# Hybrid decoder trunk on eight cores: the head's seven transfers of x and sw put on two queues in turn

### What is the reference?

```python
D_MODEL, BATCH, SEQ, DEPTH = 1024, 1, 512, 1

def reference(x, norm_g, w_in, ...):
    h = rms_norm(x, norm_g[l])
    z = h @ w_in[l]
    aq, ak, av, ag, bq, bkv, bbg, bg, cu, cg, mg = jnp.split(z, split_at, axis=-1)
    # A) differential attention on aq, ak, av; gate ag
    ya = (oa * jax.nn.silu(ag)) @ w_branch[l, 0]
    # B) sparse attention: compressed, selected and sliding window; keys and values from bkv
    yb = (ob * jax.nn.silu(bg)) @ w_branch[l, 1]
    # C) trailing means over 2/4/8/16 positions of cu
    yc = (oc * jax.nn.silu(cg)) @ w_branch[l, 2]
    g = jax.nn.sigmoid(mg.reshape(Bn, S, N_BRANCH, D))
    merged = g[:, :, 0] * ya + g[:, :, 1] * yb + g[:, :, 2] * yc
    return x + merged @ w_out[l]
```

### What does the change do?

ScalarE issues sw 0, pair 2 and pairs 4 and 5 on its own queue, ahead of its table load; SyncE issues x 0, pair 1, pair 3 and pairs 6 and 7, and then goes on as before.

```diff
+        def xw_part(eng, i):
+            a, b = PARTS[i]
+            lo, hi = NHEAD + a * 2 * SEQ, NHEAD + b * 2 * SEQ
+            dst = xw_sb[:, lo:hi] if a < 4 else ring[:, 5 + (a - 4) // 2, :]
+            eng.dma_start(dst, xw_in[:, lo:hi]).then_inc(xw_loaded[i], 16)
+
         @block.sync
         def _(sp):
-            def xw_part(i):
-                a, b = PARTS[i]
-                if i == 0:
-                    sp.dma_start(xw_sb[:, 0:NHEAD + SEQ], xw_in[:, 0:NHEAD + SEQ]).then_inc(xw_loaded[0], 16)
-                    sp.dma_start(xw_sb[:, NHEAD + SEQ:NHEAD + 2 * SEQ], xw_in[:, NHEAD + SEQ:NHEAD + 2 * SEQ]).then_inc(sw0_loaded, 16)
-                    return
-                lo = 0 if a == 0 else NHEAD + a * 2 * SEQ
-                hi = NHEAD + b * 2 * SEQ
-                dst = xw_sb[:, lo:hi] if a < 4 else ring[:, 5 + (a - 4) // 2, :]
-                sp.dma_start(dst, xw_in[:, lo:hi]).then_inc(xw_loaded[i], 16)
-
-            for i in range(len(PARTS)):
-                xw_part(i)
+            sp.dma_start(xw_sb[:, 0:NHEAD + SEQ], xw_in[:, 0:NHEAD + SEQ]).then_inc(xw_loaded[0], 16)
+            for i in (1, 3, 5):
+                xw_part(sp, i)
             sp.dma_start(misc[:, :], misc_in).then_inc(misc_done, 16)
...
         @block.scalar
         def _(act):
             link = linker(act, act_link)
+            act.dma_start(xw_sb[:, NHEAD + SEQ:NHEAD + 2 * SEQ], xw_in[:, NHEAD + SEQ:NHEAD + 2 * SEQ]).then_inc(sw0_loaded, 16)
+            for i in (2, 4):
+                xw_part(act, i)
             act.wait_ge(pool_first, 1)
             link(act.activation(warm[:, :], warm[:, :], ACT.Exp))
```

### What does the profiler show before the change?

One profiled execution on the slowest core, in us unless ns is written; L12 is line 12 of the kernel. 1 busy time (PEld: TensorE's weight loads), 2 busy tenths in 40 slices (PEclk: granted clock), 3 DMA queues, 4 the chain that ended last, 5 costly groups with the idle time before them and its releaser, 6 DMA issues.

```text
span 183.0 us, 3631 instructions; the slowest of 8 cores (181.0 to 183.0 us)
## 1 busy us (share of the span) xinstructions
PE 175.3 (96%) x1150; PEld 121.5 (66%) x1152; DVE 92.2 (50%) x185; ACT 70.1 (38%) x157; POOL 44.0 (24%) x52
## 2 busy tenths in 40 slices
PE   6999999989999999999999999999999999799892
PEld 6978877767686776887575465459454888744461
DVE  0357798468759855476205966773435000124401
ACT  3278940487164383482008341444071132000000
POOL 5100002553475997023004760001000000010000
PEclk9999999999999999999999999999999999999999
DMA  5899999999999999996677999999999999999602
GB/s 111 225 289 313 333 327 332 347 317 333 335 304 321 292 347 339 333 333 235 233 249 231 281 338 249 326 340 321 336 353 328 342 349 315 344 333 347 253 4 57
DMA packets 8402, 53.51 MB, mean 292 GB/s; under 512 B 960, under 2 KB 1216, under 8 KB 2368
## 3 DMA queue, kind: packets, MB, share of 16 engines
q1 hardware_dynamic: 7936, 52.62, 88.3%
q10 hardware_dynamic: 448, 0.66, 1.3%
HBM read 53.01 MB, written 0.26 MB: 291 GB/s over the span
## 4 chain that ended last, share of the span: by engine, by line
PE 61%; DMA 29%; SPq 4%; DVE 2%; issue 1%; ACT 0%; DVEq 0%; ACTq 0%
DMA ring<-wst 16%; DMA home_kv<-wst 13%; PE PS L1262 9%; PE PS L1213 7%; PE PS L1266 7%; PE PS L1268 6%; PE PS L1267 6%; PE PS L1274 4%; PE PS L1218 4%; PE PS L1229 4%; PE PS L1450 2%; PE PS L1418 2%; PE PS L1223 2%; PE PS L1245 2%; PE PS L1256 2%
## 5 line engine op out<-in xcount | busy, mean ns | idle before, releaser
L1262 PE MATMUL PS<-ring,ho 128*64 128x512 f32 x88 | 20.4, 596 | 0.0
L603 POOL TENSOR_TENSOR st<-st,half_pow 128x4 f32<-128x4 f32 (+2 forms) x11 | 14.5, 1317 | 1.6
L1436 PE MATMUL PS<-WT,home_h 128*128 128x256 f32 x64 | 14.1, 380 | 0.4 <-issue 0.4
L1069 DVE TENSOR_REDUCE st<-PS 128x1 f32<-128x512 f32 x12 | 8.3, 688 | 10.9 <-PE PS L1388 8.1
L602 POOL TENSOR_SCALAR st<-st 128x4 f32<-128x4 f32 (+2 forms) x11 | 4.0, 368 | 39.7 <-DVE st L984 22.6
L1436 PEld LDWEIGHTS PS<-WT,home_h 128*128 128x128 f32 x64 | 12.1, 190 | 2.2 <-issue 0.6
L618 POOL TENSOR_TENSOR U<-U,half_pow 128x80 f32<-128x80 f32 x1 | 13.3, 13299 | 0.2 <-POOL K L649 0.2
L1213 PE MATMUL PS<-ring,ho 128*64 128x256 f32 x112 | 12.9, 381 | 0.1
L1266 PE MATMUL PS<-kv_hi,hT_hi 128*128 128x512 f32 x32 | 13.0, 407 | 0.0
L1268 PE MATMUL PS<-kv_hi,hT_lo 128*128 128x512 f32 x32 | 12.7, 395 | 0.0
L1267 PE MATMUL PS<-kv_lo,hT_hi 128*128 128x512 f32 x32 | 12.6, 395 | 0.0
(11 more groups left out here) (254 smaller groups left out, 342.9 us busy)
## 6 DMA issues: line engine op xcount, KB each, us to landing
ring<-wst SPq DMA_DIRECT2D x34, 1024.0 KB, 17.9
home_h<-wst SPq DMA_DIRECT2D x3, 1024.0 KB, 10.8
home_bq<-bqw SPq DMA_DIRECT2D x2, 1072.0 KB, 21.5
ring<-xw SPq DMA_DIRECT2D x2, 1024.0 KB, 15.0
home_kv<-wst SPq DMA_DIRECT2D x2, 1024.0 KB, 25.5
home_ka<-wst SPq DMA_DIRECT2D x2, 1024.0 KB, 33.3
xw_sb<-xw SPq DMA_DIRECT2D x3, 512.0 KB, 9.1
X<-wst SPq DMA_DIRECT2D x1, 1024.0 KB, 11.6
```

Of the source, the lines that this page charges most:

```text
L603: return pool.tensor_tensor(dst, dst, half_pow[0:dst.shape[0], :].broadcast_to(list(dst.shape)), ALU.pow)
L1262: ins = pe.matmul(bank[rows_(n), :], ho[:, k, HALO:QH], w[:, o:o + BW], start=k == 0, stop=k == NK - 1)
L1436: ins = pe.matmul(PS[:, a, i * AH * Q:(i + 1) * AH * Q], x_, WT[:, t, :, :].rearrange("p h q -> p (h q)"), start=t == 0, stop=t == NT - 1)
```

### How long did it take before?

| | us |
|---|---|
| median of 3 runs | 183.23 (183.06 to 183.26) |
| the profiled execution | 184.58, its span 183.0 |
| spans of the 8 cores | 181.0 to 183.0 |
| TensorE busy | 175.3 (96%) |
| VectorE busy | 92.2 (50%) |
| ScalarE busy | 70.1 (38%) |
| DMA | 53.51 MB, mean 292 GB/s |

### Did it help?

Change in run time: +1.5%.

With the change the kernel takes 186.06 us (median of 3 runs, 185.87 to 186.13) against 183.23 us: 1.0154 times as long, 95% interval 1.0127 to 1.0182, so 2.8 us slower, where 0.7 us was forecast and 184.9 us was the end of the range. The profiled execution took 186.06 us with a longest span of 184.4 us (core 5); the spans of the cores run from 181.7 to 184.4 us.

What follows compares the result with a forecast made beforehand. TensorE, busy almost without a break, was taken as the bound, delayed only by the second tile pair's landing: 183.2 + 1.2 (late second step) - 0.6 (absorbed by a later wait) = 183.9 us, range 182.6 to 184.9.

Steps and rivals of the forecast that it cites:

- the delay of the second step: TensorE's second step at the start, waiting for x 1 and sw 1: begins about 1.2 us late, everything behind follows without slack.
- What was given back: TensorE's 0.6 us wait at the first cmp tile takes up 0.6 us of the delay; the remaining 0.6 us is kept.
- The sum itself: Whole kernel: 183.2 + 1.2 - 0.6 = 183.9 us.
- The bound by bytes: Start: about 0.5 MB more moved by the second pair's completion, 1.7 us at 296 GB/s; second queue fills 0.45 us at most.
- The rival: Start: two queues bring x 1 and the stream earlier, 0.6 us wait and most of 0.23 us gap go; 182.5 us; faster 0.24.
- the three issues that SyncE saves: Start: three issues, about 0.4 us each, move from SyncE to ScalarE, which idles there; no bytes move.

### Why was the prediction wrong?

**The direction held, and half of the mechanism.** The forecast was slower, because a needed transfer would share the DMA engines with one that is needed later. The change made the kernel 1.0154 times as long (1.0127 to 1.0182), 2.8 us, where 0.7 us was forecast.

**The main cause.** The seven transfers of x and sw (x 0 and sw 0 each by itself, then the later pairs) are used in order, and on one queue they land in order. Split over two queues they move side by side, and x 0, the first of all, which everything waits for, lands late on one core of each neighbouring pair. On the slowest core x 0 landed 6.0 us after its issue instead of 4.3, TensorE stood idle for 2.0 us, its clock fell, and its second step began at 13.61 us instead of 10.38. That core's span grew from 181.0 to 184.4 us. The first 4 us brought no more bytes for it: neighbouring cores together got 303 to 324 GB/s from 1 to 5 us with the change and 304 to 321 without it. Moving one transfer is enough: with sw 0 alone on the second queue the kernel took 1.0173 of the time before (1.0132 to 1.0214), and x 0 landed up to 6.6 us after its issue. Two more kernels show what a worse order costs, with a fall of the clock behind it: with the whole change but sw 0 put back, so that the third pair landed before sw 0 and the second, 1.0413; with only the third and the fifth and sixth pairs on the second queue, issued after x 0 had landed, 1.0412, since the third pair then took 12.5 us to land and TensorE idled 5.6 us for it.

**Company and an uneven split.** Over the eight cores x 0 took a mean of 4.9 us to land instead of 3.9. It was 6.0 to 6.1 us on four cores and 3.6 to 4.3 on their neighbours, no later than the 3.3 to 4.3 of before. So it is not the company alone that sets the time of the slowest core, but the company served unevenly between neighbours. No run separates the two, and what picks the core stays open.

**The step that failed: only the second pair was counted as delayed.** The forecast let x 0 and sw 0 land as before, without a reason given, and put the delay of the second step at 1.2 us, all of it from the second pair. It was 3.2 us on the slowest core: 1.7 us because the first step began late behind x 0, and 1.5 us because it then ran slowly. The second pair was late as well (10.0 us after its issue instead of 6.6), but TensorE did not wait for it there. An estimate: on this core the copy of x 1 (of the second pair) ended at 12.83 us, and on core 5 of the kernel with more warm-up the second step followed the end of that copy by 0.25 us, so the second pair alone would have allowed 13.1 us, 2.7 us late. With sw 0 alone moved, the second pair came in time and the late first step alone set the second (11.8 to 12.5 us, and 14.25 us where the clock fell). With the whole change and five more warm-up matmuls, which kept the clock full, both delays were equally long on the slowest core (13.23 us).

**The clock was left out.** Behind the idle 2.0 us the granted clock fell: a mean of 0.66 of full speed from 10 to 14 us, which is 1.2 GHz for part of the stretch and 2.4 GHz for the rest, and groups of 1.9 us instead of 1.1. In the change this is in part hidden, as the second pair was late as well: by the estimate above some 0.5 us of the 1.5 is left (13.61 against 13.1). With the clock kept at 1.0 by more warm-up the kernel still took 1.0131 (1.0097 to 1.0164) of the time before. With sw 0 alone moved, where the second pair was not late, the core whose clock fell was 1.8 us and more behind the late cores whose clock did not.

**What was given back was wrong as well.** The forecast took 0.6 us off, for a wait on the weights' stream at 38 us. It was read from core 0 of a profiled execution whose 184.58 us was 1.35 us over the median. With the change the other seven cores passed their delay at the fourth of the eight steps with x and sw on to their span within 0.2 us (core 5: 3.33 and 3.4 us; core 4: 0.82 and 0.8). Only core 0 absorbed some (2.47 and 0.7 us), and the slowest core sets the time. The sum itself holds up to rounding: 183.23 + 1.25 - 0.6 is 183.88.

**The bound by bytes was right for the pair of cores, not for the core.** The forecast's 1.7 us for the second pair took each core's own rate as fixed. With the change the cores of each of the four pairs parted: one got 183 to 201 GB/s from 1 to 5 us, the other 112 to 124, where before the spread was 138 to 178. The copy of the second pair began a mean of 1.24 us later than before over the eight cores, about the 1.2 us that the forecast had for the second step, but 2.0 to 2.9 us later on cores 0, 2, 5 and 6, and at most 0.8 us on the other four, two of which had it earlier than before. The slowest core sets the time, not the mean.

**The rival had a true premise.** It said that the slow start is that of a single queue and that two queues fill it. From 5 to 7 us they do: each pair of cores got 386 to 470 GB/s with the change and 210 to 274 without. Yet it bought no time, since by 14 us only 1 to 3% more had moved, and x 0 and the second pair were not the ones that came sooner. The Trainium skill, in DMA: Bandwidth & Descriptors, section Issuing engines are not separate DMA queues, says that starting DMAs from several engines saves only the sequencer's time to initiate them, since all run on the same 16 DMA engines. The trace agrees with that over 1 to 5 us and nearly over 1 to 14 us, and differs from it from 5 to 7 us.

**What was rightly dismissed.** The forecast gave the three issues that SyncE saves no worth. SyncE's later issues come 1.3 us earlier on the slowest core (`misc` at 3.76 instead of 5.04 us); that bought nothing, as forecast: `misc` landed 19.0 us after its issue instead of 17.0.

### What carries over to other kernels?

When transfers are consumed in a fixed order and the DMA engines are the limit, one queue in that order is the schedule to beat: here a second queue added 1 to 3% of bytes by 14 us and took from the transfer that is needed first. If a second queue is used at all, ask of each transfer on it what it moves ahead of, and of each left behind what now moves beside it, from the first byte on. Read what a delay costs on every core, not on the one that the page shows, and look at the granted clock behind every gap that a delay opens.

### What did the runs show of the hardware that was not expected?

- With two queues started together, one core of each neighbouring pair was served well before the other: x 0 landed 3.6 to 4.3 us after its issue on cores 1, 3, 4 and 7 and 6.0 to 6.1 us on cores 0, 2, 5 and 6, with the sum of each pair from 1 to 5 us unchanged. With one queue it was 3.3 to 4.3 us on all eight. It is not one execution: in all three of the change the two spans of every pair differ by 1.1 to 2.4 us, while in 14 executions of the kernel before at full clock 52 of 56 pairs differ by 1.0 us at most. In the run with sw 0 alone moved the late cores were 0, 2, 4 and 6, so it is not tied to a core; what picks it stays open. The Trainium skill, in HBM Reference, section Specifications (TRN2), says that the two cores of a domain share its bandwidth; the sums that stay constant from 1 to 5 us fit that, though no run shows that it is the memory that limits them, and the uneven split is this case's own.
- With one queue the stream had a hole: from 5 to 7 us a pair of cores got 210 to 274 GB/s, against 497 to 520 from 3 to 5 us and 550 to 613 from 7 to 10. With two queues started together it got 386 to 470 there. What makes the hole stays open.
- A 512 KB transfer issued on an idle second queue while the first was well filled moved nothing for 4.3 us and took 12.5 us to land.
- The length of a gap alone does not tell whether the clock falls. In the change, idles of 2.0, 2.0 and 1.8 us behind the warm-up matmuls (cores 5, 2 and 6) were followed by a mean granted clock of 0.66, 0.64 and 0.57 from 10 to 14 us, and 1.4 us on core 0 by the full clock. With sw 0 alone moved, 2.1 us on core 6 were followed by 0.57, but 2.8 us on core 0 and 2.3 us on core 4 by the full clock.
